# Earlier buffers, loads and tables between the projections and the output product of a conv, pool and expert block

## What was changed

The last group's pooled outputs (group 3, second half) go to `h_ps` 2 and `mod_ps` instead of taking turns in the three banks, and their two products, their evacuation and their difference are handed to the next phase: TensorE does them between the two column halves of the first output tile, ScalarE after rounding the second tile, VectorE after the first tile's remainder. The second tile's input goes to a buffer of its own (`u2` 1) and is loaded once the variances are done; the two first tiles of x are loaded after block NM-3, into the first third of the weight buffers, and the rounded tiles take the other two thirds. The rounding of the second tile stands before the wait for the five broadcast rows. ScalarE's Sqrt and Silu tables are loaded by small activations placed earlier; the order of roots, squares, Silu and differences changes.

```diff
+    late = [at_unit[1, "pool", CG - 1, s] for s in range(SPH)]
+    bank_of = lambda n: (h_ps[2], mod_ps)[late.index(n)] if n in late else h_ps[n % NHB]
...
+            "evac_first": n_act(late[0] - 1), "sig_done": late[0], "last_group_done": at_unit[1, NM - 3, SPH - 1] + 1}
...
+        def table(function, n):
+
+            nc.scalar.activation(persist["warm"][:, n:n + 1], eps_col[:], function)
+
         pool_out(1, 0)
         pool_in(1, 2, 0)
         square(0)
         pool_out(1, 1)
         square(1)
         pool_in(1, 3, 0)
+        table(ACT.Sqrt, 0)
+        take_root(0)
         square(2)
-        take_root(0)
+        take_root(1)
         square(3)
-        take_root(1)
+        table(ACT.Silu, 1)
+        silu(0)
         pool_in(1, 2, 1)
-        silu(0)
+        table(ACT.Sqrt, 2)
         take_root(2)
         take_root(3)
         silu(1)
         pool_in(1, 3, 1)
         pool_out(1, 2)
 
-        def rest():
+        def norms():
             silu(2)
-            pool_out(1, 3)
             silu(3)
 
-        return rest
+        return norms, lambda: pool_out(1, 3)
...
         center(3)
+        normalise(0)
         difference_part(3, 0)
-        normalise(0)
         normalise(1)
         difference_part(2, 1)
         normalise(2)
         normalise(3)
-        difference_part(3, 1)
         settle()
+        return lambda: difference_part(3, 1)
...
         def free_bank(n):
-            if n >= NHB:
+            if n in late:
+                pe.wait_ge(evac_act, n_act(late[0] - 1))
+                pe.wait_ge(part_taken, 6)
+            elif n >= NHB:
...
         pooled(1, 2)
-        pooled(1, 3)
+        return lambda: pooled(1, 3)
...
-        mix_hi = [persist["w_in_hi"][:, n] for n in range(2)]
-        mix_lo = [persist["w_in_lo"][:, n] for n in range(2)]
-        xt = [fixed(f"xt{n}", place[name] + 2 * 4 * D, [P, D]) for n, name in enumerate(("w_in_hi", "w_in_lo"))]
+        mix_hi = [persist["w_in_hi"][:, 1 + n] for n in range(2)]
+        mix_lo = [persist["w_in_lo"][:, 1 + n] for n in range(2)]
+        xt = [fixed(f"xt{n}", place[name], [P, D]) for n, name in enumerate(("w_in_hi", "w_in_lo"))]
...
+        mix_src = lambda t: u2[1][:].rearrange("p (k n) -> p k n", k=KD) if t == 1 else mix_raw[t % 2]
...
+            sp.wait_ge(seam["h_ready"], seam["last_group_done"])
+            load_x(0)
+            load_x(1)
             sp.wait_ge(seam["h_ready"], seam["first_cols_done"])
             load_wo(0)
             sp.wait_ge(seam["w_lo_ready"], 2 * NM)
             load_mix(0)
+            sp.wait_ge(seam["var_ready"], NSUB)
+            load_mix(1)
             sp.wait_ge(seam["h_ready"], seam["last_cols_done"])
             load_wo(1)
-            load_x(0)
-            sp.wait_ge(seam["h_ready"], seam["all_units"])
             sp.wait_ge(seam["d_ready"], 2 * CG + 2)
-            load_mix(1)
             sp.wait_ge(seam["row_out"], 32)
             sp.wait_ge(seam["b_row_out"], 16)
             spread = lambda n: row_spill[n:n + 1, :].broadcast_to([P, D])
             given = lambda n: rows[n:n + 1, :].broadcast_to([P, D])
+            sp.wait_ge(seam["h_ready"], seam["sig_done"])
             for row, src in ((b_mix, spread(0)), (g_u2, spread(1)), (g_x1, given(ROW_G1)), (b_u2, spread(2)), (b_x1, given(ROW_B1))):
                 sp.dma_start(row[:], src).then_inc(s_rows, 16)
-            load_x(1)
+            sp.wait_ge(seam["h_ready"], seam["all_units"])
...
                 else:
-                    act.wait_ge(seam["h_ready"], seam["block_done"](NM - 3 + t))
-                nc.scalar.activation(mix_hi[t % 2], mix_raw[t % 2], ACT.Copy).then_inc(hi_done, 1)
+                    act.wait_ge(seam["h_ready"], seam["block_done"](NM - 2 + t))
+                nc.scalar.activation(mix_hi[t % 2], mix_src(t), ACT.Copy).then_inc(hi_done, 1)
...
             hi(0)
-            front_rest()
+            norms()
+            hi(1)
+            last_pooled()
             act.wait_ge(s_rows, 16 * 5)
             for row in (g_x1, b_x1):
                 nc.scalar.activation(row[:], row[:], ACT.Copy, scale=ALPHA).then_inc(alpha_rows, 1)
             for t in range(NT):
-                if t + 1 < NT:
+                if 1 < t + 1 < NT:
                     hi(t + 1)
...
             lo(0)
+            last_difference()
             for t in range(NT - 1):
                 step(t)
...
-                elif t == 0:
-                    pe.wait_ge(seam["evac_act"], seam["evac_all"])
+                else:
+                    pe.wait_ge(seam["evac_act"], seam["evac_all"] if t else seam["evac_first"])
                 product(t, 0, early(t))
+                if t == 0:
+                    last_pooled()
                 product(t, 1, late(t))
```

More of the change, by code:

```diff
@@ L239, in front_phase @@
             "first_cols_done": at_unit[1, NM - 1, 0] + 1, "last_cols_done": at_unit[1, NM - 1, SPH - 1] + 1,
-            "evac_all": n_act(len(plan) - 1)}
+            "evac_all": n_act(len(plan) - 1),
+            "evac_first": n_act(late[0] - 1), "sig_done": late[0], "last_group_done": at_unit[1, NM - 3, SPH - 1] + 1}
     def sync(sp):
@@ L333, in gate @@
                 act.wait_ge(evac_dve, n_dve(at_unit[before]))
-            nc.scalar.activation(sig[:, s, :], h_ps[n % NHB][:], ACT.Sigmoid,
+            nc.scalar.activation(sig[:, s, :], bank_of(n)[:], ACT.Sigmoid,
                                  bias=col[:, COL_BIN + 2 * j:COL_BIN + 2 * j + 1]).then_inc(evac_act, 1)
@@ L343, in pool_in @@
                 act.wait_ge(h_ready, done + 1)
-            nc.scalar.activation(pp[:, g % 2, PHALO + s * SUB:PHALO + (s + 1) * SUB], h_ps[n % NHB][:], ACT.Identity,
+            nc.scalar.activation(pp[:, g % 2, PHALO + s * SUB:PHALO + (s + 1) * SUB], bank_of(n)[:], ACT.Identity,
                                  bias=col[:, COL_BIN + m:COL_BIN + m + 1]).then_inc(evac_act, 1)
@@ L354, in pool_out @@
                 act.wait_ge(h_ready, n + 1)
-                nc.scalar.activation(yb_sb(half, g)[:, s * SUB:(s + 1) * SUB], h_ps[n % NHB][:], ACT.Copy,
+                nc.scalar.activation(yb_sb(half, g)[:, s * SUB:(s + 1) * SUB], bank_of(n)[:], ACT.Copy,
                                      scale=col[:, COL_PSC + g:COL_PSC + g + 1]).then_inc(evac_act, 1)
@@ L552, in evac @@
             turned[0] += 1
-            nc.vector.scalar_tensor_tensor(out=v[:], in0=h_ps[n % NHB][:], scalar=col[:, COL_BIN + m:COL_BIN + m + 1],
+            nc.vector.scalar_tensor_tensor(out=v[:], in0=bank_of(n)[:], scalar=col[:, COL_BIN + m:COL_BIN + m + 1],
                                            in1=sig[:, s, :], op0=ALU.add, op1=ALU.mult).then_inc(evac_dve, 1)
@@ L832, in project @@
                 h, l = w_hi[:, mm % NW, k, :], w_lo[:, mm % NW, k, :]
-                nc.tensor.matmul(h_ps[n % NHB][:], h, u_hi[:, k, at], start=(k == 0), stop=False)
-                nc.tensor.matmul(h_ps[n % NHB][:], h, u_lo[:, k, at], start=False, stop=False)
-                ins = nc.tensor.matmul(h_ps[n % NHB][:], l, u_hi[:, k, at], start=False, stop=(k == KD - 1))
+                nc.tensor.matmul(bank_of(n)[:], h, u_hi[:, k, at], start=(k == 0), stop=False)
+                nc.tensor.matmul(bank_of(n)[:], h, u_lo[:, k, at], start=False, stop=False)
+                ins = nc.tensor.matmul(bank_of(n)[:], l, u_hi[:, k, at], start=False, stop=(k == KD - 1))
                 if half:
@@ L851, in pooled @@
                 d = d_part(g, s) if parted else pp[:, g % 2, PHALO + s * SUB:PHALO + (s + 1) * SUB]
-                nc.tensor.matmul(h_ps[n % NHB][:], poolw_sb[:, g, :], d,
+                nc.tensor.matmul(bank_of(n)[:], poolw_sb[:, g, :], d,
                                  start=True, stop=True).then_inc(h_ready, 1)
@@ L1054, in load_mix @@
                     sp.wait_ge(seam["mix_out"][q % 2], 32 * (q // 2 + 1))
-                sp.dma_start(mix_raw[t % 2], mix_t[t // TPC, t % TPC]).then_inc(mix_in[t % 2], 16)
+                sp.dma_start(mix_src(t), mix_t[t // TPC, t % TPC]).then_inc(mix_in[t % 2], 16)
             def load_x(t):
@@ L1100, in sync, with scalar @@
                     sp.dma_start(stage[:, t - 3, :], w_exp[0, t - 3]).then_inc(stage_in[t - 3], 16)
-        def scalar(act, front_rest):
+        def scalar(act, norms, last_pooled):
             def hi(t):
@@ L1142, in scalar, with vector @@
             scores(NBATCH - 1)
-        def vector(dve):
+        def vector(dve, last_difference):
             chained = [0]
@@ L1166, in lo @@
                     dve.wait_ge(mm_done, t - 1)
-                nc.vector.tensor_tensor(out=mix_lo[t % 2], in0=mix_raw[t % 2], in1=mix_hi[t % 2].bitcast(f32),
+                nc.vector.tensor_tensor(out=mix_lo[t % 2], in0=mix_src(t), in1=mix_hi[t % 2].bitcast(f32),
                                         op=ALU.subtract).then_inc(lo_done, 1)
@@ L1419, in gpsimd, with tensor @@
                                          in_offset=bass.IndirectOffsetOnAxis(ap=ids[0][:, 0:1], axis=0)).then_inc(xg_in[0], 16)
```

(16 more changed lines are left out.)

## The computation

```python
for l in range(DEPTH):                                   # DEPTH = 1, S = 2048, D = 1024
    mod = c_act @ w_ada[l] + b_ada[l]
    sh1, sc1, g1, sh2, sc2, g2 = split(mod, 6)
    u = x * (1.0 + sc1) + sh1
    h = u @ w_in[l] + b_in[l]                            # 1024 -> 1536
    a, gate, p = h[..., :512], h[..., 512:1024], h[..., 1024:]
    # v = a * sigmoid(gate); 31-tap depthwise causal conv; layer norm over 512 channels; silu
    ya = _conformer_conv_group(a, gate, conv_w, conv_b, conv_ln_g, conv_ln_b)
    # 4 groups of 128 channels: (causal mean over 2, 4, 8, 16 positions - p) @ pool_w[g] * pool_scale
    yb = _multiscale_pool_group(p, pool_w, pool_scale)
    mix = concatenate([ya, yb], -1) @ w_out[l] + b_out[l]
    x = _layer_norm(ALPHA * x + (1.0 + g1) * mix, ln1_g, ln1_b)
    u2 = x * (1.0 + sc2) + sh2
    f = _grouped_moe(u2, ...)                            # sigmoid router, 32 experts, 2 per token
    x = _layer_norm(ALPHA * x + (1.0 + g2) * f, ln2_g, ln2_b)
```

## Where the time went without the edit

| | |
|---|---|
| median of 3 runs | 1710.55 us (1708.4 to 1711.7) |
| profiled execution, its own time | 1700.28 us |
| its span in the trace | 1698.6 us |
| TensorE matmul busy | 1516.9 us, 89% |
| VectorE busy | 1081.3 us, 64% |
| ScalarE busy | 734.0 us, 43% |
| mean granted TensorE clock | 0.961 of full |
| first and last start of the output product | 450.0 us and 684.2 us |

### Its profile

One profiled execution on the slowest core, in us unless ns is written; L12 is line 12 of the kernel. 1 busy time (PEld: TensorE's weight loads), 2 busy tenths in 40 slices (PEclk: granted clock), 3 DMA queues, 4 the chain that ended last, 5 costly groups with the idle time before them and its releaser, 6 DMA issues.

```text
span 1698.6 us, 24616 instructions
## 1 busy us (share of the span) xinstructions
PE 1516.9 (89%) x7163; PEld 1229.3 (72%) x7164; DVE 1081.3 (64%) x1250; ACT 734.0 (43%) x914; POOL 255.9 (15%) x311
## 2 busy tenths in 40 slices
PE   1998979999789999369999999999999999999574
PEld 1777768886478888248888888888888888888331
DVE  6566233446577888744563557868686846667299
ACT  2321231113522112323553557768586736665243
POOL 0001320113110221411010010110010100110161
PEclk9998989999889999679999999999999999999798
DMA  7797453683865666146775559969798958687885
GB/s 286 276 364 280 169 186 149 246 294 125 298 194 199 135 214 146 50 149 212 279 277 210 210 216 392 408 257 410 283 409 318 364 204 334 263 317 262 315 302 196
DMA packets 140473, 433.02 MB, mean 255 GB/s; under 512 B 15171, under 2 KB 40003, under 8 KB 137350
## 3 DMA queue, kind: packets, MB, share of 16 engines
q1 hardware_dynamic: 96448, 302.52, 48.4%
q0 software_dynamic: 26448, 88.40, 15.4%
q10 hardware_dynamic: 17526, 41.44, 6.2%
HBM read 348.65 MB, written 83.65 MB: 255 GB/s over the span
## 4 chain that ended last, share of the span: by engine, by line
PE 76%; DVE 10%; DMA 5%; issue 5%; ACT 2%; SPq 0%; ACTq 0%; POOL 0%; DVEq 0%; POOLq 0%
PE gate_ps L1799 5%; PE gate_ps L1801 5%; PE gate_ps L1800 5%; PE y_ps L1811 5%; PE up_ps L1799 5%; PE up_ps L1801 5%; PE y_ps L1812 5%; PE y_ps L1813 5%; PE up_ps L1800 5%; PE h_ps L833 4%; PE h_ps L835 4%; PE h_ps L834 4%; PE mm_ps L1465 3%; PE xT_ps L1785 3%; PE mm_ps L1467 2%
## 5 line engine op out<-in xcount | busy, mean ns | idle before, releaser
L1737 DVE TENSOR_TENSOR wx_lo<-stage,wx_hi 128x1024 fp32r<-128x1024 f32 x384 | 443.5, 1218 | 86.3 <-ACT wx_hi L1670 86.1
L1670 ACT ACTIVATE wx_hi<-stage 128x1024 fp32r<-128x1024 f32 x384 | 374.1, 1051 | 21.4 <-ACT yo L1684 21.3
L833 PE MATMUL h_ps<-u_hi,w_in_hi 128*128 128x512 f32 x384 | 164.2, 428 | 24.3 <-DVE u_lo L540 12.1
L1799 PE MATMUL gate_ps<-wx_hi,xe_hi 128*128 128x512 f32 x376 | 148.7, 396 | 7.3 <-DVE xe_lo L1742 5.0
L1811 PE MATMUL y_ps<-wx_hi,h_hi 128*128 128x512 f32 x376 | 147.1, 391 | 8.4 <-DVE h_lo L1747 8.4
L835 PE MATMUL h_ps<-u_hi,w_in_lo 128*128 128x512 f32 x384 | 152.4, 397 | 0.0
L834 PE MATMUL h_ps<-u_lo,w_in_hi 128*128 128x512 f32 x384 | 152.1, 396 | 0.0
L1799 PE MATMUL up_ps<-wx_hi,xe_hi 128*128 128x512 f32 x376 | 150.9, 401 | 0.0
L1801 PE MATMUL gate_ps<-wx_hi,xe_lo 128*128 128x512 f32 x376 | 147.4, 392 | 0.0
L1800 PE MATMUL gate_ps<-wx_lo,xe_hi 128*128 128x512 f32 x376 | 147.4, 392 | 0.0
L1812 PE MATMUL y_ps<-wx_lo,h_hi 128*128 128x512 f32 x376 | 147.0, 391 | 0.0
(11 more groups left out here) (248 smaller groups left out, 2697.8 us busy)
## 6 DMA issues: line engine op xcount, KB each, us to landing
stage<-in_w_exp SPq DMA_DIRECT2D x384, 512.0 KB, 7.6
slots<-in_w_ada SPq DMA_DIRECT2D x48, 512.0 KB, 8.0
y_dram<-yo ACTq DMA_DIRECT2D x47, 512.0 KB, 6.7
y_dram<-zero POOLq DMA_DIRECT2D x8, 2048.0 KB, 13.5
slots<-in_conv_t SPq DMA_DIRECT2D x16, 1024.0 KB, 5.3
w_raw<-in_w_in SPq DMA_DIRECT2D x24, 512.0 KB, 7.3
x_raw<-in_xT SPq DMA_DIRECT2D x8, 1024.0 KB, 7.7
mix_spill<-slots ACTq DMA_DIRECT2D x16, 512.0 KB, 7.6
```

Source lines behind the costliest of these rows:

```text
L833: nc.tensor.matmul(h_ps[n % NHB][:], h, u_hi[:, k, at], start=(k == 0), stop=False)
L1670: nc.scalar.activation(w_hi[:, i, :], stage[:, i, :], ACT.Copy).then_inc(hi_done[matrix], 1)
L1737: nc.vector.tensor_tensor(out=w_lo[:, i, :], in0=stage[:, i, :], in1=w_hi[:, i, :].bitcast(f32), op=ALU.subtract).then_inc(lo_done[matrix], 1)
L1799: nc.tensor.matmul(out, x_hi[:, k, :], w_hi[:, i, at], start=(k == 0), stop=False)
```

## A guess before measuring

The prediction took VectorE's chain of normalisations, then DMA landing the five broadcast rows at 469.5 us, as the bounds. 4 + 11 + 2 - 5 - 2.5 = 9.5 us, less 1 us, gave 8.5 us: 1702.0 us, between 1696.0 and 1708.5.

## Measured

Change in run time: -0.67%.

The changed kernel takes 1697.32 us (median of 4 runs, 1696.45 to 1698.73) against 1710.12 us for the kernel before (4 runs, 1708.4 to 1711.7): a ratio of 0.9933 with the 95% interval [0.9918, 0.9947]. By that ratio the change saves 11.5 us, between 9.1 and 14.0 (the two medians themselves are 12.8 us apart). The profiled execution took 1696.45 us with a span of 1694.9 us, only 3.7 us under the span of before (1698.6 us). The stage that the change touches gives more than that, as its rows show.

The account below looks back on a forecast made before the run.

Parts of the forecast that it names:

- The 11.0 us wait of TensorE after the first tile goes: After the first output tile: the second tile's rounding stands ahead of the rows, so TensorE's 11.0 us wait goes; credited 11 us.
- The rows land some 4 us sooner, near 466: DMA: three transfers of 0.5 MB leave the saturated stretch; at 409 GB/s the five broadcast rows land some 4 us sooner.
- The first tile starts 4 us sooner, of which 1.5 us remain: First output tile: starts 4 us earlier, with 2 to 3 us held up by second-half output weights still in transfer.
- Square roots and tables loaded ahead let VectorE start 3 us sooner: Before the first tile: square roots with their table already loaded let VectorE start normalising some 3 us sooner.
- A table load of 1.28 us: ScalarE, square roots: loading their table takes 1.28 us, which the change does ahead.
- A new wait of some 5 us at the third tile: Third tile: its input and rounding stand behind the rows, second scaling and first square root; 5 us taken off.
- The clock returns 2 us: TensorE after the 11.0 us wait: most of the time at reduced clock that follows goes, some 2 us.
- The store of the last pooled output delays the third tile's load: Strongest way to slower: store lands behind the rows, holds that load over 12 us, 1714 us; slower by over 0.2%: 0.04.
- One us lost in the later routing: Later routing: 1 us of the summed 9.5 us gain is let go there, leaving 8.5 us.

## Looking back

### Why the prediction was right, and where its steps were not

The forecast was faster, 1702.0 us in a range of 1696.0 to 1708.5; measured were 1697.3 us. The predicted gain of 8.5 us stands against 11.5 us (9.1 to 14.0) in the first set of runs and 8.9 us (5.8 to 11.8) in a second one on the same kernels. The direction and the place were right, and so were the two causes that carry the gain. But most terms of the sum had the wrong size or the wrong place, and that the total came out near the measured time is in part luck: 11 us, 4 - 2.5 = 1.5 us and 2 us were credited for the wait, the early first tile and the clock, and 5 us taken off for a wait at the third tile. The measured gain at the second tile's sum was 9.2 us (10.4 in a second profile), made of 5.2 us for the moved rounding and about 4 us for the earlier rows, which the sum didn't have as a term of its own.

**The main cause.** The gain comes from two things: ScalarE rounds the second tile before it waits for the five broadcast rows (5.2 us), and 1.5 MB of other loads are out of the saturated DMA stretch, so that the rows land 4.0 us sooner (3.4 to 4 us). With the rounding alone moved, in the kernel before, the second tile's sum came 5.2 us sooner and the kernel took 0.9956 of its time [0.9942, 0.9969]. With the loads alone put back in the changed kernel, the rows landed 3.4 us later and that sum 3.2 us later (4.4 us against a second profile of the change). With rounding and loads left and the tables, the orders and the pooled products inside the first tile undone, the sum came 8.8 us sooner than before (41.9 instead of 50.7 us from the last projection product; the whole change gives 41.5 and 40.3) and the ratio was 0.9934 [0.9919, 0.9949], that of the whole change; what is left over, 0.4 to 1.6 us, is hardly more than the 1.2 us that two profiles of one kernel differ by. The split between rounding and loads rests on these rows: the timed runs of the rounding alone (7.5 us by the ratio), of the change without the early loads (8.9 us) and of the whole change (11.5 and 8.9 us) have overlapping intervals.

That it is the bytes which make the rows land sooner, and not that the rows are asked for sooner (at 447.3 to 449.4 us instead of 449.8 to 455.8), is seen in what the DMA engines moved from 10 us after the start of the last projection product until the rows had landed (kernel before, then changed kernel; the last two numbers are DMA share and GB/s):

```profile
446.80:469.60 22.80, 14.85 (x50) 10.63 (x50) 1.29 (x2) 4.02 (x7) 0.00 (x0) 0.80 1.06 400
446.40:465.10 18.70, 18.36 (x71) 14.39 (x72) 2.12 (x3) 4.25 (x6) 0.00 (x0) 0.91 1.05 403
```

That is 9.1 MB before and 7.5 MB after, a difference of three transfers of 0.52 MB, on engines that were full from end to end in both. With the three loads put back it was 8.8 MB in 22.0 us, at 401 GB/s.

**The 11.0 us wait of TensorE after the first tile goes: right, but not worth 11.** It went, as predicted. The moved rounding alone gave 5.2 us, because the landing of the rows was the next limit only a little behind: from their landing VectorE needs 8.0 us for the norm of the first tile (465.21 to 473.17 us), for which TensorE waits within the second tile, and it goes on with the rest of that tile and with the third tile's remainder before it takes the second tile's sum. With the rounding ahead of the rows, that sum started 11.7 to 12.7 us after the rows had landed in five profiles of four kernels, whether their first tile started early or late; in the kernel before it took 17.9 us. (In the kernel with rounding and loads only it took 14.2 us.) Taking off what VectorE stood idle in that time leaves 11.6 to 11.7 us in all six: VectorE's own work behind the rows is the limit. Its idle time was almost all a wait for the rounding of the third tile, whose remainder it takes ahead of the sum (0.57 us in the changed kernel, none in its second profile, 2.58 us with rounding and loads only); for TensorE it waited 0.58 us in the changed kernel and 0.22 us with the rounding alone, and not at all in the other four.

**The rows land some 4 us sooner, near 466: right.** They landed at 465.1 us. The DMA engines moved 374 to 413 GB/s from 440 to 465 us at a DMA share of 1.02 to 1.06, and three transfers of 0.52 MB at 400 GB/s are 3.9 us. In such a stretch only bytes taken out, or moved ahead of it, help. The Trainium skill, "DMA: Bandwidth & Descriptors", section on where 436 GB/s comes from, gives a fabric ceiling of 435 GB/s; the trace agrees in so far as the stretch stays below it, by 5 to 14%.

**The first tile starts 4 us sooner, of which 1.5 us remain: wrong.** It started 3.2 us sooner (446.7 instead of 450.0 us; 2.9 us counted from the last projection product) and nothing of it remained at the second tile's sum. With the last difference and pooled products put back ahead of it, it started 3.5 us later again and the second tile's sum did not move (40.8 us against 41.5 and 40.3). The time was not taken by output weights still in transfer, as was assumed: the profile shows no wait of TensorE within the first tile. It went into the wait for the first tile's norm, 3.34 us with the early start and 1.15 us without.

**Square roots and tables loaded ahead let VectorE start 3 us sooner and so end sooner: half right.** The first reciprocal started 3.6 us sooner, counted from the last projection product. But the last normalisation ended only 0.7 us sooner, because VectorE then stood idle for a difference that GpSimd had not prepared. In the changed kernel:

```profile
426.09 2.50 DVE L606 TENSOR_TENSOR vT<-vT,v 128x512 f32<-128x512 f32 x4
431.87 0.69 DVE L631 SCALAR_TENSOR_TENSOR sig<-s_ab,pp 128x512 f32<-128x512 f32 x1 [3.27 <-POOLq L806]
```

GpSimd starts when ScalarE has evacuated the projection of that group. That evacuation had been moved behind a Silu (2.92 us) and a table load, and ran at 427.19 instead of 424.89 us, so that GpSimd started at 427.96 instead of 425.66 us. The prediction followed the roots and not the row that changed place with them. What was gained at the start was lost to the same reordering: the third reciprocal started 3.9 us ahead of the last projection product in both kernels, and the 0.7 us come from a shorter last normalisation (3.59 instead of 4.28 us).

**A table load of 1.28 us: right.** Every load in these timelines takes 1.28 us. The Trainium skill, "ScalarE: Activation LUTs", section on what ACT_TABLE_LOAD costs, gives about 1283 ns for the load, which the trace matches, and about 1380 ns more for a drain, which doesn't show here: before, the activation ahead of the load at 425.60 us ended at 425.58 and the one behind it started at 426.90, 1.3 us in all. The measurement decides for this kernel.

**A new wait of some 5 us at the third tile: wrong place and size.** TensorE's new wait, 3.34 us (1.85 us in the second profile of the changed kernel), was in the second tile, for the transposes of the first; ahead of the third tile it waited for nothing. The third tile's rounding, which waited 4.26 us for its input, held VectorE for 0.57 us. In the kernel with nothing but loads and rounding it came later, held VectorE for 2.58 us, and TensorE idled 1.54 us ahead of the third tile.

**The clock returns 2 us: in one profile of two, and not at the second tile's sum.** The row that the forecast read for it, 465 to 470 us at 0.71, lies within the idle stretch and not behind it. In the kernel before, the clock granted behind the 11.0 us wait was 0.50 (1.2 GHz) and then 0.76 on average (length, busy us and instructions of PE, PEld, DVE, ACT, POOL, granted clock, DMA share, GB/s):

```profile
470.00:475.00 5.00, 1.20 (x3) 1.01 (x4) 2.45 (x3) 3.77 (x4) 2.84 (x40) 0.50 0.50 145
475.00:480.00 5.00, 5.00 (x19) 3.94 (x18) 4.89 (x6) 1.36 (x2) 0.03 (x1) 0.76 0.74 206
```

In the changed kernel that idle stretch is gone, and 465 to 470 us is granted in full. But in its first profile the clock fell again behind the new wait of 3.34 us: the products there took 0.43 us each for 3.9 us, and the third tile's sum came 18.4 us after the transposes had begun (18.4 us also with the rounding alone, behind a wait of 4.38 us). In its second profile, behind a wait of 1.85 us, the clock stayed at 1.00 and the same work took 16.8 us (16.9 us with the pooled products put back, behind 1.15 us). So a fall of the clock costs some 1.6 us at the third tile here. At the second tile's sum it can cost the changed kernel no more than the 0.58 us for which VectorE waited there for TensorE.

**The store of the last pooled output delays the third tile's load and makes the kernel slower: the order came, the cost did not.** The store was issued at 456.32 us and landed 10.5 us later, behind the rows, and SyncE waited 1.3 us for it alone before it issued the third tile's load at 467.78 us. But the third tile's rounding ran at 473.85 us, 4.7 us sooner than before, and VectorE waited 0.57 us for it, not 12.

**One us lost in the later routing: not a fixed cost.** In the first profile the gain shrank from 9.2 us at the second tile's sum to 5.1 us at the last tile's, with 2.35 us lost around a late input. In a second profile of the same kernel it was 10.4 and 10.3 us, so next to nothing was lost.

### What to carry to other kernels

When an engine's program holds a wait for a late transfer, look for work behind it, in the same program, that doesn't need the transfer: here one rounding of 1 us stood behind five rows and cost 5.2 us. Then find what limits next before adding up gains, since the saved waits don't add: taking out an 11.0 us wait gave 5.2 us, and starting the first tile 3 us sooner gave nothing, as both ran into the landing of the rows and the 11.6 us of VectorE's work behind it; in a saturated DMA stretch the lever that worked was moving 1.5 MB out of it. And when an order is changed for the sake of one chain, check the neighbour that was moved back: a third engine may be waiting for it.

### What was not expected of the hardware

Two profiles of one kernel differ by more than half of what this change is worth, and mostly in the stages that it doesn't touch: the last projections began at 436.8 and 439.9 us in the kernel before, and at 436.4 and 438.2 us in the changed one, and the spans were 1698.6 and 1704.1 us, and 1694.9 and 1689.1 us. From one pair of spans the change would have been read as 3.7 us or as 15.0 us. Counting from a fixed instruction just ahead of the change brought the two profiles of each kernel to within 1.2 us at the second tile's sum.

Issuing a store can itself hold ScalarE: two stores took 0.93 us to issue at 426 us, but 5.09 us at 456 us in the kernel with rounding and loads only, and 2.97 us at 453 us in the kernel before. Full DMA engines alone don't explain it, since with the pooled products put back two such stores took 0.96 us at 456.53 us, at a DMA share of 1.08; what decides it stays open. In the changed kernel these stores went out at 448.25 us in 1.02 us, since they no longer stood behind the evacuation of the last pooled group, and the second rounding ran at 449.37 instead of 460.91 us. What those 11 us were worth was not measured by itself; the kernel with the late rounding was 0.4 to 1.6 us behind the whole change at the second tile's sum, this and all its other differences taken together.
